# A decoder step on one core: cached keys turned by VectorE in 32x32 blocks, and even tiles projected into banks of their own

## The chip, the cores and the metric

The kernel runs on one core of a Trainium2 chip. The metric is the time of one execution on the device, in microseconds, as the median of three runs. Beside it stands one profiled execution, whose trace gives every instruction's start and duration on its engine: TensorE (PE, with its weight loads as PEld), VectorE (DVE), ScalarE (ACT), GpSimd (POOL), and SyncE (SP), which issues most DMAs.

## The reference, cut to what matters

One layer of a hybrid decoder is applied to a prompt of 16 + 1024 tokens and to 8 samples of 8 new tokens each, D_MODEL = 1024, all in fp32. Both go through a common input projection, attention with a forget gate (8 heads of 64), a state-space group and a pooling group; then an output projection, LayerNorm, a mixture of 16 experts of which each token uses 2, and another LayerNorm. The change touches the samples' attention over the cache, the output projection beside it, and the experts' weights:

```python
k_past = cache_k[page_table, l].reshape(bs, past_len, N_HEADS, HEAD_DIM)   # 8 samples, 2 pages of 128 tokens each
...
K = jnp.concatenate([k_past.astype(k.dtype), k], axis=1)
s = jnp.einsum('bqhd,bkhd->bhqk', q, K) * SCALE        # plus the gates' cumulative sums and the mask
pr = jax.nn.softmax(jnp.where(mask, s, NEG_INF), axis=-1)
...
h = layer_norm(ALPHA * x + mix @ w_out, ln1_g, ln1_b)
...
w_sel = jnp.take_along_axis(aff, idx, axis=-1)         # idx: the 2 chosen experts
w_sel = w_sel / w_sel.sum(-1, keepdims=True)
```

The scores contract over the head dimension, but the cache comes with tokens on partitions, so each page of keys has to be turned before TensorE can use it.

## The kernel before, in words

Each engine has its own hand-written program, and the engines meet at semaphores; nothing is planned by a scheduler. Three phases come one after the other, each closed by a barrier of all engines. The first projects and scans the state-space part. The second (about 205 to 493 us) is the prompt's attention: four pairs of heads `i`, nine query tiles `t` each; while pair `i` is worked on, the keys and queries of pair `i + 1` are projected in six units `u`, and `projected` copies them out of PSUM on VectorE. A unit's last columns are the samples' new keys and queries, which go to `ks_T` and `qs_T`. At the end of this phase SP loads the first samples' cache pages and the stream `h_all`, and the phase doesn't end until they have landed.

The third phase begins at about 495 us. Up to about 667 us it walks over nine tiles `t` of 128 tokens (t = 8 holds the 64 sample rows). For each tile TensorE runs `project` in four quarters: 16 matrix products of 128 x 512, each of which shows as two records, so that a quarter has 8 records; two quarters sum into one bank of 512 columns. VectorE's `residual` (L2917) adds the stream, and `measure`, `scale_shift` and `gained` do the LayerNorm with ScalarE (`deviation`, `centre`). TensorE's `turn` transposes the finished rows (L2266), ScalarE's `x_turned` copies them, `route_parts` and `route` make the router's logits, `shift_logits` completes them on VectorE. GpSimd adds the LayerNorm's shift (L2862). In three batches of tiles VectorE then runs `choose` (the two experts of each token), `weights` (their weights) and, one tile later, `slots` (the row of the expert's buffer), and GpSimd scatters the rows.

Woven into these tiles is the attention of the samples over the cache, two samples `d` to a pair of tiles. In the even tile TensorE turns the keys (`turn_keys`, L2324: two halves of the pair, eight 128x128 transposes each, into banks 6 and 7), ScalarE's `keys` copies them into `kT`, `new_keys` on VectorE appends the new tokens' keys, and `scores` runs at the end of the tile. In the odd tile follow maxima, exponentials, `turn_probabilities`, `weigh`, `turn_outputs` and the copies of `outputs`, again through banks 6 and 7. All tiles but the last project into banks 0 and 1, so a tile's first quarter waits for the residual of the tile before (`s_res`).

Queues: SP issues the key pages of the next pair (`load_keys`) as soon as the pair's keys are turned, then its values, and after `s_uc` reaches 4 the experts' weights. GpSimd issues the scatters. Behind the tiles, from about 667 to 912 us, TensorE runs the experts, and a last LayerNorm closes the kernel.

The order that TensorE is given in an odd and an even tile (t >= 1), before:

```python
if t % 2 == 0:
    turn_keys(d, 0)
turn(t - 1)
project(t, 0)
...
route_parts(t - 1)
if t % 2 == 0:
    turn_keys(d, 1)
project(t, 1)
...
route(t - 1)
project(t, 2)
...
project(t, 3)
if t % 2 == 0:
    scores(d)
```

Of the kernel before, what the change touches and what calls it, by code (L numbers as in the profile page):

```python
# [26 lines left out]
P = 128  # L27
# [68 lines left out]
def hybrid_step(nc, A, O):  # L96

    ctx = ExitStack()
    with ctx:
# [1110 lines left out]

        with phase() as (mem, block):
# [178 lines left out]
            def _(sp):  # L1390
# [58 lines left out]
                for i in range(2):  # L1449
                    for j in range(NPAGE):  # L1450
                        sp.dma_start(kc[:, i, j, :], ck[bass.ds(page(sp, i, j), 1), :, :]
                                     .rearrange("a p n -> p (a n)")).then_inc(s_kv, 16)
                        sp.dma_start(vc[:, i, j, :], cv[bass.ds(page(sp, i, j), 1), :, :]
                                     .rearrange("a p n -> p (a n)")).then_inc(s_kv, 16)
# [10 lines left out]
                sp.wait_ge(s_kv, 16 * 4 * NPAGE)  # L1465
# [205 lines left out]
            def _(dve):  # L1671
# [44 lines left out]
                def projected(i, u):  # L1716
# [3 lines left out]
                    if u < 3:  # L1720
                        if pn < cn:
                            V.tensor_copy(ks_T[:, i, :], b[:, pn:cn])
                        ins = V.tensor_copy(kT[i % 2][:, c0:c0 + cn], b[:, 0:cn])
                    else:
                        if pn < cn:
                            V.tensor_scalar(qs_T[:, i, :], b[:, pn:cn], SCALE, None, ALU.mult)
# [80 lines left out]
        with phase() as (mem, block):  # L1807
# [28 lines left out]
            qdiag = qbd.rearrange("p (b a n) -> p a b n", b=BS, n=80)  # L1836
# [116 lines left out]
            B_HT, B_LG, B_SC, B_K, B_PT, B_OUT = 2, 4, 5, (6, 7), 6, 7  # L1953
# [6 lines left out]
            s_kt = sem("d_keys_turned")  # L1960
            s_kc = sem("d_keys_copied")
# [271 lines left out]
            def _(pe):  # L2233
                T = nc.tensor

                def project(t, quarter, part_=slice(0, 4)):

                    if quarter == 0:
                        if t == NT - 1:
                            pe.wait_ge(s_uc, 4)  # L2240
                        elif t >= 1:
                            pe.wait_ge(s_res, t)
# [68 lines left out]
                def turn_keys(d, i):  # L2311

                    if d >= 1:
                        pe.wait_ge(s_k[i], 32 * d)
                    for c in range(2):
                        if i == 1:
                            pe.wait_ge(s_kc, 4 * d + c + 1)
                        elif d >= 1 and c == 0:
                            pe.wait_ge(s_uc, d)
                        elif d >= 1:  # L2320
                            pe.wait_ge(s_wo, d)
                        for a in (2 * c, 2 * c + 1):
                            for j in range(NPAGE):
                                last = T.transpose(bank[B_K[c]][:, ((a % 2) * 2 + j) * P:((a % 2) * 2 + j + 1) * P],  # L2324
                                                   kc[:, i, j, a * P:(a + 1) * P], ident[:, :])
                        last.then_inc(s_kt, 1)

                def scores(d):
                    pe.wait_ge(s_q, d + 1)
                    pe.wait_ge(s_kc, 4 * d + 4)  # L2330
# [7 lines left out]
                    for n in range(7):  # L2338
                        for i in range(2):
                            b = 2 * d + i  # L2340
                            rows, at = slice(64 * i, 64 * i + 64), (0, 64 * i)
                            if n < 4:
                                T.matmul(z[rows, 0:NK], qbd[:, b * 320 + 64 * n:b * 320 + 64 * n + 64], kT[:, i, n, :],  # L2343
# [134 lines left out]
                for t in range(NT - 2):  # L2478
                    d = t // 2
                    if t % 2 == 0:  # L2480
                        turn_keys(d, 0)
                    if t >= 1:
                        turn(t - 1)
                    project(t, 0)
                    if t % 2:
                        turn_probabilities(d)
                    if t >= 1:
                        route_parts(t - 1)
                    if t % 2 == 0:
# [824 lines left out]
```

## Time and profile before

| | |
|---|---|
| median of 3 runs | 967.84 us (966.95 to 969.17) |
| profiled execution | 967.7 us, span of its instructions 966.0 us |
| mean granted TensorE clock | 0.988 |
| TensorE busy | 897.4 us, 93% |
| VectorE busy | 437.1 us, 45% |
| ScalarE busy | 316.4 us, 33% |
| GpSimd busy | 212.8 us, 22% |

The span goes from the first to the last instruction; the device's time is 1.7 us longer. A busy share is a mean over the whole span. Matmuls overlap their neighbours, so a busy TensorE is not one at its peak. A granted clock of 1.00 is 2.4 GHz, 0.50 is 1.2 GHz.

### The profile page before, as it was taken

Reading aid. Unit: us, or ns where it says so; the run is one execution under the profiler, and the core shown is the slowest. Engines: PE = TensorE matmul, PEld = TensorE weight load, DVE = VectorE, ACT = ScalarE, POOL = GpSimd, SP = SyncE. Lnnn points to the kernel's source line nnn. Section 1 sums busy time; section 2 is a strip of 40 time slices with the busy share of each in tenths; the row PEclk is TensorE's granted clock in tenths of the full one; section 3 lists DMA queues with packets and bytes.
Section 4 is the critical chain, followed back from the end, with each engine's and each line's share of the span. In section 5 each row is a group of like instructions: output and inputs, shape, how many; then the busy total and the mean of one; then the engine's idle time right before and its main releaser. Section 6 shows DMA issues by size and latency. Waiting matters only on the chain. (4 is left out here: it accounts for less than half of the span.)

```text
span 966.0 us, 13978 instructions
## 1 busy us (share of the span) xinstructions
PE 897.4 (93%) x5135; PEld 570.3 (59%) x5135; DVE 437.1 (45%) x1303; ACT 316.4 (33%) x649; POOL 212.8 (22%) x297
## 2 busy tenths in 40 slices
PE   5899999999999999999889999999898999999975
PEld 5655645555566655556564545445686887877521
DVE  5589789812344444344643242776600000001157
ACT  6751515622233233234522333423212121121312
POOL 3079000002102145771120000152100000000065
PEclk9999999999999999999999999999999999999998
DMA  9450000363994015331940211148898978977285
GB/s 238 140 208 1 2 0 1 110 225 68 412 426 124 27 45 163 145 110 65 331 155 33 78 45 44 46 195 338 328 330 310 325 298 272 386 228 279 89 337 218
DMA packets 63679, 173.25 MB, mean 179 GB/s; under 512 B 17416, under 2 KB 26687, under 8 KB 58103
## 3 DMA queue, kind: packets, MB, share of 16 engines
q1 hardware_dynamic: 55143, 141.64, 41.7%
q0 software_dynamic: 8368, 30.41, 8.8%
q8 instruction: 43, 0.70, 0.3%
q10 hardware_dynamic: 96, 0.26, 0.1%
q14 instruction: 29, 0.24, 0.1%
HBM read 113.24 MB, written 59.11 MB: 178 GB/s over the span
## 5 line engine op out<-in xcount | busy, mean ns | idle before, releaser
L1496 PE MATMUL banks<-xT,arena 128*128 128x384 f32 (+1 forms) x384 | 123.9, 478 | 6.0 <-DVE mx L1707 4.1
L2254 PE MATMUL banks<-arena,mixT 128*128 128x512 f32 x256 | 116.7, 601 | 0.0
L1496 PEld LDWEIGHTS banks<-xT,arena 128*128 128x128 f32 x384 | 71.5, 190 | 57.0 <-DVE mx L1707 10.8
L1615 ACT ACTIVATE arena<-arena,mx 128x128 f32<-128x128 f32 (+8 forms) x72 | 58.6, 814 | 77.1 <-DVE mx L1707 76.6
L2428 PEld LDWEIGHTS banks<-mixT,arena 128*128 128x128 f32 x576 | 79.2, 194 | 6.8 <-issue 6.7
L2428 PE MATMUL banks<-mixT,arena 128*128 128x160 f32 (+1 forms) x576 | 81.1, 302 | 0.8 <-issue 0.8
L2254 PEld LDWEIGHTS banks<-arena,mixT 128*128 128x128 f32 x256 | 46.8, 192 | 49.3 <-issue 49.3
L2894 POOL DMA_INDIRECT arena<-y_park,slot_s x17 | 16.1, 948 | 232.4 <-DMA y_park<-arena 227.5
L535 PE MATMUL banks<-mixT,xT 128*128 128x512 f32 x144 | 62.7, 594 | 0.0
L2428 PEld LDWEIGHTS banks<-mixT,v_tok 128*128 128x128 f32 x448 | 60.3, 190 | 3.1 <-issue 3.1
L2428 PE MATMUL banks<-mixT,v_tok 128*128 128x160 f32 (+1 forms) x448 | 61.1, 296 | 0.0
L2458 PE MATMUL banks<-arena,mixT 128*128 128x512 f32 x128 | 57.2, 592 | 0.0
L1378 POOL TENSOR_TENSOR diag<-arena,causal 128x128 f32<-128x128 f32 (+1 forms) x72 | 30.0, 432 | 123.3 <-DVE mx L1707 118.4
L1527 PE MATMUL banks<-ident,arena 128*128 128x128 f32 (+1 forms) x360 | 47.8, 265 | 7.9 <-ACT arena L1615 2.9
L3194 DVE COPY arena<-banks 128x512 f32<-128x512 f32 x20 | 13.8, 692 | 88.6 <-PE banks L2458 64.0
L462 POOL COPY arena<-arena 32x96 f32<-32x96 f32 (+1 forms) x96 | 42.8, 446 | 47.0 <-DMA x_park<-arena 43.0
L3171 DVE TENSOR_TENSOR mixT<-mixT,banks 128x320 f32<-128x320 f32 (+1 forms) x16 | 7.7, 480 | 98.6 <-PE banks L2428 98.6
L494 PE MATMUL banks<-xT,v_tok 128*128 128x384 f32 (+1 forms) x160 | 50.8, 473 | 1.2 <-issue 1.2
L1527 PEld LDWEIGHTS banks<-ident,arena 128*128 128x128 f32 (+1 forms) x360 | 36.5, 139 | 24.9 <-issue 9.9
L1516 PE MATMUL banks<-arena 64*128 64x512 f32 (+5 forms) x240 | 49.2, 512 | 1.6 <-DVE mx L1707 1.6
L1707 DVE CUSTOM_DVE_ANT_0 arena<-banks,arena 128x512 f32<-128x512 f32 (+4 forms) x64 | 36.1, 587 | 29.1 <-PE banks L1516 29.1
L2862 POOL TENSOR_TENSOR xT<-xT,gb 128x1024 f32<-128x1024 f32 x8 | 19.8, 2476 | 129.3 <-DVE xT L2943 129.3
(434 smaller groups left out, 1374.3 us busy)
## 6 DMA issues: line engine op xcount, KB each, us to landing
arena<-in_w_down SPq DMA_DIRECT2D x16, 1024.0 KB, 8.4
arena<-in_w_gate SPq DMA_DIRECT2D x9, 1024.0 KB, 7.5
arena<-in_w_up SPq DMA_DIRECT2D x9, 1024.0 KB, 9.9
x_slots<-xT SPq DMA_DIRECT2D x4, 2048.0 KB, 13.8
y_park<-xT SPq DMA_DIRECT2D x4, 2048.0 KB, 30.6
y_park<-arena SPq DMA_DIRECT2D x16, 512.0 KB, 4.7
v_tok<-in_w_gate SPq DMA_DIRECT2D x7, 1024.0 KB, 6.5
v_tok<-in_w_up SPq DMA_DIRECT2D x7, 1024.0 KB, 6.3
```

Of the source, the lines that this page charges most:

```text
L462: last = G.tensor_copy(U4[32 * j:32 * j + 32, 4 * m + q, c0:c1], uT[32 * q:32 * q + 32, m, L * c0:L * c1].rearrange("p (c j) -> p c j", j= ...
L494: last = T.matmul(bank[2 + n % 2][:, 0:cn], w[:, k, m * P:(m + 1) * P], xT[:, k, c0:c0 + cn], start=(k == 0), stop=(k == KD - 1))
L535: last = T.matmul(bank[t % 2][:, :], xT[:, k, t * P:(t + 1) * P], w_v[:, k, :], start=(k == 0), stop=(k == KD - 1))
L1378: G.tensor_tensor(diag[:, n % 4, 0:w], nb[i % 2][:, h, t * P:t * P + w], causal[:, META:META + w], ALU.add).then_inc(s_dg, 1)
L1496: last = T.matmul(b[:, 0:cn], w[:, k, :], xT[:, k, c0:c0 + cn], start=(k == 0), stop=(k == KD - 1))
L1516: T.matmul(b[0:nq(t), 0:w], qT[i % 2][r, t * P:t * P + nq(t)], kT[i % 2][r, c0:c0 + w], start=True, stop=True).then_inc(s_ring, 1)
L1527: last = T.transpose(b[0:w, j * q:(j + 1) * q], sc[(NT * i + t) % 2][h][0:q, kb * P:kb * P + w], ident[0:q, 0:q])
L1615: S.activation(row, row, ACT.Exp, bias=mx[0:q, 2 * t + h, len(parts(t)) - 1:len(parts(t))], scale=-1.0, accum_out=lsum[0:q, 2 * t + h:2 * ...
L1707: ins = V.tensor_tensor_reduce(sc[(NT * i + t) % 2][h][0:q, k0:k0 + kn], b[0:q, k0 - c0:k0 - c0 + kn], row, -1.0, 3.0e38 if first else mx[ ...
L2254: last = T.matmul(bank[half], mixT[:, k, META + t * P:META + (t + 1) * P], w_oh[half][:, k, :], start=(k == 0), stop=(k == KD - 1))
L2428: last = T.matmul(bank[gu_bank(e) + which][:, CAP * j:CAP * j + n], w[:, k * DE + j * P:k * DE + (j + 1) * P], xall[:, e % 5, k, 0:n], sta ...
L2458: last = T.matmul(bank[out_bank(out_no(e)) + half], hid[e % 6][:, j, 0:MAIN], w_dn[e % 5][:, j * D + 512 * half:j * D + 512 * half + 512], ...
```

## The change

Four things are done together.

1. The cached keys are no longer turned by TensorE. A page is loaded by four DMAs instead of one, so that the columns of a pair of heads `c` stand on the 32 partitions 32c to 32c + 31, and VectorE turns each sample's two pages with one `transpose` of 32x32 blocks (128 partitions x 1024 elements), straight into `kT`. ScalarE's `keys` leaves. The contraction of `scores` then runs over 32 dimensions of four head pairs at a time instead of 128 dimensions of one pair; `qheads` and the copies to `ks_T` and `qs_T` follow that order.
2. Even tiles project into banks 6 and 7, odd tiles into 0 and 1. The wait for `s_res` ahead of `project` leaves; an even tile from t = 2 on waits for the copies of `outputs` instead. An even tile begins with its own first quarter, and the turning of the tile before comes behind it.
3. `new_keys(0)` stands behind the two products that make the router's tables (`w_rg`, `w_rb`) instead of ahead of them.
4. `weights` runs once for all nine tiles, behind `hidden(0)`, instead of batch by batch.

```diff
+        def load_key_page(sp, d, i, j, signal):
+            keys = ck[bass.ds(page(sp, 2 * d + i, j), 1), :, :].rearrange("a (g r) n -> r (a g) n", r=32)
+            for c in range(4):
+                sp.dma_start(kc[32 * c:32 * c + 32, i, j, :].rearrange("p (g n) -> p g n", g=4),
+                             keys[:, :, P * c:P * (c + 1)]).then_inc(signal, 16)
...
                     if u < 3:
                         if pn < cn:
-                            V.tensor_copy(ks_T[:, i, :], b[:, pn:cn])
+                            for a in range(4):
+                                V.tensor_copy(ks_T[32 * i:32 * i + 32, a, :], b[32 * a:32 * a + 32, pn:cn])
...
                 def load_keys(d):
-                    sp.wait_ge(s_kt, 4 * d)
                     for i in range(2):
+                        sp.wait_ge(s_kc, 2 * d - 1 + i)
                         for j in range(NPAGE):
-                            sp.dma_start(kc[:, i, j, :], ck[bass.ds(page(sp, 2 * d + i, j), 1), :, :]
-                                         .rearrange("a p n -> p (a n)")).then_inc(s_k[i], 16)
+                            load_key_page(sp, d, i, j, s_k[i])
...
-                    if quarter == 0:
-                        if t == NT - 1:
-                            pe.wait_ge(s_uc, 4)
-                        elif t >= 1:
-                            pe.wait_ge(s_res, t)
+                    if quarter == 0 and part_.start == 0 and t >= 2 and t % 2 == 0:
+                        pe.wait_ge(s_uc, t // 2)
...
-                            last = T.matmul(bank[half], mixT[:, k, META + t * P:META + (t + 1) * P],
+                            last = T.matmul(bank[(0 if t % 2 else 6) + half], mixT[:, k, META + t * P:META + (t + 1) * P],
...
                 for t in range(NT - 2):
                     d = t // 2
+                    if t % 2:
...
+                    else:
+                        project(t, 0)
+                        if t == 0:
+                            project(t, 1)
+                            gain_sums()
+                        else:
+                            turn(t - 1)
+                            project(t, 1, slice(0, 2))
+                            route_parts(t - 1)
+                            project(t, 1, slice(2, 4))
+                            route(t - 1)
+                        project(t, 2)
+                        project(t, 3)
                         scores(d)
...
                 def new_keys(d):
                     if d >= 1:
                         dve.wait_ge(s_sc, d)
+                    for i in range(2):
+                        if d >= 1:
+                            dve.wait_ge(s_k[i], 128 * d)
+                        V.transpose(kT[:, i, :, 0:PAST].rearrange("p a (m n) -> p m a n", n=32),
+                                    kc[:, i, :, :].rearrange("p j (g a n) -> p (j g) a n", g=4, a=4)).then_inc(s_kc, 1)
...
-                for half in range(2):
-                    V.tensor_copy(qdiag[64 * half:64 * half + 64, :, :, TS * half:TS * half + TS],
-                                  qs_T[64 * half:64 * half + 64, :, :].rearrange("p a (b n) -> p a b n", b=BS))
+                for c in range(4):
+                    for h in range(2):
+                        at = 2 * TS * c + TS * h
+                        V.tensor_copy(qheads[32 * c:32 * c + 32, h, :, :, at:at + TS],
+                                      qs_T[32 * c:32 * c + 32, 2 * h:2 * h + 2, :].rearrange("p a (b n) -> p b a n", b=BS))
...
-                new_keys(0)
                 V.tensor_tensor(w_rg[:, :, 0:E], w_r[:, :, :], gcol[:, 0, :].unsqueeze(2).to_broadcast([P, KD, E]),
                                 ALU.mult).then_inc(s_gk, 1)
                 V.tensor_tensor(w_rb, w_r[:, :, :], gcol[:, 1, :].unsqueeze(2).to_broadcast([P, KD, E]),
                                 ALU.mult).then_inc(s_gk, 1)
+                new_keys(0)
                 dve.wait_ge(s_gs, 1)
...
                     if t == 5:
                         choose(0)
-                        weights(0)
...
                     if t == 6:
                         choose(1)
-                        weights(1)
...
                 hidden(0)
-                weights(2)
-                weights(3)
+                weights()
```

## Rows read from the trace of the kernel before

**Rows 1.** The page: busy time, share of the span, instructions.

```profile
PE 897.4 (93%) x5135; PEld 570.3 (59%) x5135; DVE 437.1 (45%) x1303; ACT 316.4 (33%) x649; POOL 212.8 (22%) x297
```

**Rows 2.** Chain that ended last, tile 0: start, us, what.

```profile
495.29 1.88 PE banks L2324 x8
497.17 4.30 PE banks L2254 x8
501.47 0.87 PE banks L2324 x8
```

**Rows 3.** The same chain, from tile 5's last quarters to tile 7.

```profile
613.45 3.50 PE banks L2254 x8
616.97 1.23 DVE xT L2917
618.25 1.09 PE banks L2266 x8
...
623.36 1.02 PE banks L2324 x8
624.38 3.44 PE banks L2254 x8
...
634.91 1.93 PE banks L2343 x16
...
637.73 1.02 PE banks L2266 x8
...
643.61 1.80 PE banks L2254 x4
```

**Rows 4.** Waits of TensorE, 495 to 700: us in total, times, longest.

```profile
PE banks L2266 <- DVE xT L2917: 1.3, 3, 0.4
```

**Rows 5.** Windows: length, busy by engine, PEclk, DMA share, GB/s.

```profile
497.25:498.25 1.00, 1.00 (x2) 0.39 (x2) 0.00 (x0) 0.55 (x1) 1.00 (x6) 0.50 1.03 340
684.00:685.00 1.00, 1.00 (x6) 1.00 (x6) 0.86 (x5) 0.00 (x0) 0.00 (x0) 0.50 1.00 418
728.90:730.00 1.10, 1.03 (x9) 1.03 (x10) 0.00 (x0) 0.28 (x1) 0.00 (x0) 1.00 1.04 428
```

**Rows 6.** VectorE's timeline, third phase's start: start, us, [idle before <-releaser].

```profile
499.12 0.66 DVE L3093 COPY v_tok<-qs_T 64x256 f32<-64x256 f32 x2 [5.63 <-POOL arena L2833]
...
501.60 0.67 DVE L3103 COPY v_tok<-par 128x1024 f32<-128x1024 f32 x1
...
502.50 0.27 DVE L3108 TENSOR_TENSOR w_rb<-w_r,gcol 128x128 f32<-128x128 f32 x1
```

**Rows 7.** VectorE's timeline in tiles 5 and 6.

```profile
614.19 0.86 DVE L2982 COPY mixT<-banks 64x16 f32<-64x16 f32 x8
...
623.34 1.23 DVE L2943 TENSOR_TENSOR xT<-xT,gb 128x1024 f32<-128x1024 f32 x1 [1.31 <-ACT xT L2656]
...
625.66 1.41 DVE L2987 TENSOR_TENSOR arena<-arena 128x64 f32<-128x64 f32 x1
...
634.78 0.22 DVE L2987 TENSOR_TENSOR arena<-arena 128x64 f32<-128x64 f32 x1
...
635.89 1.22 DVE L2917 SCALAR_TENSOR_TENSOR xT<-xT,banks 128x1024 f32<-128x1024 f32 x1
```

**Rows 8.** GpSimd's timeline in tile 6.

```profile
624.64 2.34 POOL L2862 TENSOR_TENSOR xT<-xT,gb 128x1024 f32<-128x1024 f32 x1 [18.07 <-DVE xT L2943]
```

**Rows 9.** TensorE's timeline, behind two idle stretches of the expert stage.

```profile
681.96 0.37 PE L2302 MATMUL banks<-arena,v_tok 128*128 128x16 f32 x2 [2.57 <-DVE arena L3037]
...
728.97 1.16 PE L2419 MATMUL banks<-ident,arena 128*128 128x128 f32 x8 [2.42 <-DMA arena<-x_slots]
```

**Rows 10.** VectorE's timeline, first queries of the attention phase.

```profile
233.99 0.23 DVE L1726 TENSOR_SCALAR qs_T<-banks 128x64 f32<-128x64 f32 x1 [3.96 <-PE banks L1496]
```

**Rows 11.** SP's timeline, its last issue in the attention phase.

```profile
469.39 0.59 SPq L1459 DMA_DIRECT2D xT<-x_park  x1
```

**Rows 12.** Waits of SP, 380 to 700: us in total, times, longest.

```profile
SPq L1466 <- DMA xT<-x_park: 11.6, 1, 11.6
```

More of the change, by code:

```diff
@@ L1450, in _ @@
                     for j in range(NPAGE):
-                        sp.dma_start(kc[:, i, j, :], ck[bass.ds(page(sp, i, j), 1), :, :]
-                                     .rearrange("a p n -> p (a n)")).then_inc(s_kv, 16)
+                        load_key_page(sp, 0, i, j, s_kv)
                         sp.dma_start(vc[:, i, j, :], cv[bass.ds(page(sp, i, j), 1), :, :]
@@ L1725, in projected @@
                         if pn < cn:
-                            V.tensor_scalar(qs_T[:, i, :], b[:, pn:cn], SCALE, None, ALU.mult)
+                            for a in range(4):
+                                V.tensor_scalar(qs_T[32 * i:32 * i + 32, a, :], b[32 * a:32 * a + 32, pn:cn], SCALE, None,
+                                                ALU.mult)
                         ins = V.tensor_scalar(qT[i % 2][:, c0:c0 + cn], b[:, 0:cn], SCALE, None, ALU.mult)
@@ L2309, in ranks @@
                     last.then_inc(s_rk, 1)
[L2311 to L2326, printed above, removed]
                 def scores(d):
                     pe.wait_ge(s_q, d + 1)
-                    pe.wait_ge(s_kc, 4 * d + 4)
+                    pe.wait_ge(s_kc, 2 * d + 2)
                     if d == 0:
@@ L2675, in take_logits @@
                     S.activation(el[:, t, :], shift_l[:, t, :], ACT.Exp, scale=-1.0).then_inc(s_lc, 1)
-                def keys(d, i):
-                    if d >= 1:
-                        act.wait_ge(s_sc, d)
-                    for c in range(2):
-                        act.wait_ge(s_kt, 4 * d + 2 * i + c + 1)
-                        S.copy(kT[:, i, 2 * c:2 * c + 2, 0:PAST],
-                               bank[B_K[c]][:, :].rearrange("p (a n) -> p a n", a=2)).then_inc(s_kc, 1)
                 for t in range(NT):
                     d, dec = t // 2, t < BS
-                    if dec and t % 2 == 0:
-                        keys(d, 0)
                     if t >= 1:
@@ L2700, in _ @@
                         take_parts(t - 1)
-                    if dec and t % 2 == 0:
-                        keys(d, 1)
-                    elif dec:
+                    if dec and t % 2:
                         if t == NT - 2:
@@ L2916, in residual @@
                     dve.wait_ge(s_mm, t + 1)
-                    V.scalar_tensor_tensor(h_all[:, t, :], h_all[:, t, :], ALPHA, duo[0][:, :], ALU.mult, ALU.add).then_inc(s_res, 1)
+                    V.scalar_tensor_tensor(h_all[:, t, :], h_all[:, t, :], ALPHA, duo[0 if t % 2 else 3][:, :], ALU.mult,
+                                           ALU.add).then_inc(s_res, 1)
                 def residual_samples():
@@ L3037, in choose, with weights @@
                     V.tensor_tensor(both[:, ts, :], sel[:, ts, 0, :], sel[:, ts, 1, :], ALU.add).then_inc(s_both, 1)
-                def weights(b):
-                    t0, t1 = BATCH[b]
-                    n = t1 - t0
-                    ts = slice(t0, t1)
+                def weights():
+                    n = NT
+                    ts = slice(0, NT)
                     tt(scr[:, ts, :, :], sel[:, ts, :, :], aff[:, ts, :].unsqueeze(2).to_broadcast([P, n, 2, E]), ALU.mult)
```

36 lines of the change are left out of this document (11 added, 25 removed).

## The prediction

> **What bounds the kernel now.** The page's busy times come first: TensorE is busy 93% of the span, VectorE 45% [rows 1]. That is a mean over unlike stages, so the stage that the change rewrites is read by itself: the output projection with the sample attention in it, about 495 to 660 us, where the chain of work that ended last runs through TensorE almost alone. In the chain of tile 0 the reader is to see two lots of eight key transposes, 1.88 and 0.87 us [rows 2]. In the chain of tile 6 (tiles 2 and 4 have the same pattern) there is a hop to VectorE: the projection of tile 5 ends at 616.95, VectorE adds the residual (L2917) until 618.20, and only then TensorE turns h (L2266, 618.25). The first key transposes hide under that hop; the second, 1.02 us, stand in the chain [rows 3]. In the tiles the waits list has TensorE wait for nothing but that residual, three times, 1.3 us in all [rows 4]. So TensorE's order sets the time, and what leaves that order is a gain as long as VectorE, which takes the work over, isn't late.
>
> **The change part by part.**
>
> *Tile 0.* The key transposes go: 1.88 + 0.87 us. But the phase starts at half clock: the granted clock reads 0.50 there, the 1.2 GHz level [rows 5]. At full clock eight transposes take 1.02 and the projection's 4.30 would be 3.44 [rows 3]. That surplus of 1.7 now falls on the projection alone, so 1.9 us are saved, not 2.75. TensorE reaches the gain sums at 495.3 + 2 x 3.44 + 1.7 = 503.9. They wait for VectorE's router tables, finished at 502.77 [rows 6]. Before them stand two copies for the query diagonal, 0.66 together; they become eight smaller ones. Nearest rows: 0.33 each for 64x256 (2.6 in all), 0.11 each for 64x16 [rows 6, 7]. I take 0.23, 1.8 in all; less the 0.1 of the new-key copy, now behind the tables, the tables end near 503.8 to 504.6. Wait: 0.3 (0 to 0.8). **Tile 0: -1.6.**
>
> *What a VectorE transpose costs* no row shows. One covers 128 x 1024 elements. Bounds: 0.67 for a 128x1024 copy [rows 6], below; above, 32 blocks of 32 columns at 0.11 each, the step of the smallest copies [rows 7], 3.5. I take the 1.23 of the 128x1024 product with gain (L2943) [rows 7], 1.14 from start to start, so 2.3 for the two: both stream 1024 elements with one result each. The Trainium skill ("VectorE: DVE Perf Modes", Rules for kernel authors) speaks against the move: a 128x128 transpose belongs on TensorE if PSUM will do as its destination. By the same page's 311 ns for a 128x128 bf16 block (The three transpose paths) the pair would be 16 x 0.311 = 5.0 us, an estimate, and the time 2.7 us longer than mine; no run here shows it yet.
>
> *Tiles 2 and 4.* The even tile has its own banks, so it starts at once. The hop (616.95 to 618.25, 1.3 us) and the second transposes (1.02) leave; the second quarter is cut in two halves of 1.80 instead of one of 3.44 (+0.16), and one more switch costs 0.1 [rows 3]. From end of the last tile to the scores: 634.91 - 616.95 = 17.96 becomes 15.9. The chain residual, turn, centre, gain on VectorE is now ruled by the later turning: gain followed turning's start by 5.09 (618.25 to 623.34), so it begins 3.5 + 5.1 = 8.6 into the tile and ends at 9.7; with the transposes and the copy the keys are there at 12.2, before the scores at 15.9. Cover left: 3.7 us. ScalarE's four copies per pair just leave. **-2.05 each, -4.1.**
>
> *Tile 6* is different, because behind the keys VectorE has slots(0), choose(1) and then residual(6), which TensorE's next step, turn(6), waits for. Before, residual(6) started 18.92 us after residual(5) (616.97 to 635.89) and ended 0.6 before TensorE came (637.73) [rows 3, 7]. Now: gain comes 2.2 later (8.6 instead of 6.4); the transposes add 2.3; the first batch of slots no longer sits out GpSimd's add, where a 128x64 product took 1.41 instead of 0.22 [rows 7, 8], about -1.0 since the small copy waits a little; weights(1) leaves, 634.78 to 635.89, -1.1 [rows 7]. 18.9 + 2.2 + 2.3 - 1.0 - 1.1 = 21.3, and with the residual's 1.22 turn(6) can start 22.55 into the tile. TensorE is there at 15.9 + 2.82 (scores, 634.91 to 637.73) = 18.7. It stalls 3.8 us. Tile 6 with its scores goes from 20.78 to 22.55: **+1.8**, where 2.05 had been saved in the others. Scores(3) also wait for slots(0): 15.2 against 15.9, just covered.
>
> *The clock.* A wait of 2.57 us up to 681.96 was followed by half clock (0.50 at 684 to 685), one of 2.42 up to 728.97 was not (1.00) [rows 5, 9]. 3.8 us without matmuls lies on the side of those that lost the clock. Price by tile 0's rows: **+1.7** (0 if it holds).
>
> *Attention phase.* Four narrow copies in place of one, eight times: 24 more. All on the path they would be 24 x 0.23 = 5.5 [rows 10]; but VectorE idles 3.96 us ahead of the first pair, and in the later six other work of TensorE lies between. Only at the very first scores is nothing else at hand: **+0.3**. The key loads become 16 issues instead of 4. SP issued its last load at 469.39, waited 11.6 us for its data, to 481.6 [rows 11, 12], and the next phase began at 495.3; twelve issues more at 0.4 to 0.6 are 5 to 7 us, inside those 13. In the projection phase a pair's 16 issues have a whole tile pair, some 40 us, until VectorE asks for the keys; SP's value loads behind them wait for the weighting of the pair before anyway.
>
> *Weights for all tiles at once.* What it takes away at t=5 stands ahead of a copy that TensorE reaches later, and at the end five instructions replace ten, while TensorE is in expert 1's matmuls: 0, and if that cover were gone, half a microsecond of gain.
>
> Behind turn(6) everything hangs on it as before, so the shift goes to the end. Sum: -1.6 - 4.1 + 1.8 + 1.7 + 0.3 = -1.9. The profiled execution took 967.7 (0.1 under the median of the three runs), so **965.8 us**.
>
> **The rivals.**
>
> *The clock holds* during the stall (for: the wait of 2.42; against: that of 2.57): 964.1.
>
> *GpSimd holds the transposes off.* GpSimd's add starts 0.2 after the gain ends and lasts 2.34 [rows 8]; products with both inputs in SBUF do wait for it (1.41). If the second transpose did too, residual(6) would be 2.3 later: 968.1. Against: a transpose reads one tensor. The Trainium skill ("SBUF — State Buffer", SBUF: two separate sides) has the rule: one lock on a shared port pair, which VectorE takes with two SBUF inputs or in a two-port mode. The trace agrees for the product (1.41); for a transpose no run here shows it yet.
>
> *A transpose at some 2.3 us* (half the rate assumed): 2.2 more at tile 6, about 968.0.
>
> *Slower: each transpose pays by the block*, 3.5 us. Then the keys end at 9.7 + 7.1 = 16.8 in tiles 2 and 4, 0.9 behind TensorE, and residual(6) is 4.7 later: 965.8 + 1.8 + 4.7 = 972.3. Against 965.8 the turning point is 2.0 more at tile 6, that is 2.2 us a transpose; past 3.1 us the kernel is slower by over 0.2%.
>
> *No stall at turn(6)*, VectorE's chain shorter than I read it: tile 6 saves 2.05 and keeps the clock: -1.6 - 6.15 + 0.3, 960.2. Against: the chain had only 0.6 us to spare before.
>
> **How the numbers follow.** Forecast 0.45 (its own range 964.9 to 966.8), clock holds 0.22, GpSimd 0.10, half rate 0.11, by the block 0.08, no stall 0.04. A measurement of this kernel can tell about 0.2% (1.9 us) from no change: faster is below 965.9, slower above 969.8. Faster: 0.25 of the forecast's 0.45, 0.21 of the next and the 0.04, 0.50. Slower: the 0.08 and 0.02 of tails. Same: 0.40. The range leaves out the two outer cases and thin tails: 963.4 to 968.7.
>
> **What would show it.** In the profile after: no L2324 group; two VectorE transposes per even tile at 1.1 to 1.3 us; from the end of an odd tile's projection to the scores 15.9 us at tiles 2 and 4; at tile 6 TensorE waiting nearly 4 us for L2917 ahead of turn(6), and a granted clock near 0.5 behind it; the gain sums waiting under 1 us for VectorE; the phase's start still near 495.5. It would be wrong if the transposes' mean is far from 1.2, if the wait at turn(6) isn't there, or if the matmuls behind it keep full clock; and the shift must pass the expert stage undiminished, where two of TensorE's waits end on DMA.

## The result, and the profile after

The changed kernel takes 962.02 us (median of 20 executions, 958.54 to 967.48), the kernel before beside it 967.37 (20 executions, 963.39 to 970.40). The ratio is 0.9952, 95% interval 0.9938 to 0.9966, which is 4.6 us (the two medians alone part by 5.4): faster, by more than the 1.9 forecast, and the median lies 1.4 us under the range. The ratios given here and below leave out two slow executions, one of weights_by_batch (2387.6 us) and one of keys_alone (1532.2 us). The profiled execution took 959.19 us with a span of 957.5, one of the quickest of the 20; its distance to the profile of before, 8.5 us, is therefore not the effect.

The page, busy times (answers to [rows 1]); TensorE has 64 instructions less, the key transposes:

```profile
PE 888.8 (93%) x5071; PEld 562.0 (59%) x5071; DVE 449.6 (47%) x1326; ACT 307.6 (32%) x633; POOL 212.6 (22%) x297
```

The chain that ended last, tile 0, then tiles 5 to 7 (answers to [rows 2, 3]): start, us, what.

```profile
493.96 8.80 PE banks L2258 x16
502.76 0.43 PE banks L2277 x2
503.20 0.22 PE banks L2279 x2
503.42 6.87 PE banks L2258 x16
510.29 1.93 PE banks L2330 x16
...
606.10 6.92 PE banks L2258 x16
...
619.03 2.36 DVE arena L2937 x2
...
630.53 1.23 DVE xT L2893
...
631.80 1.97 PE banks L2270 x8
633.76 3.96 PE banks L2258 x8
```

In tile 0 nothing stands between the projection and the gain sums (L2277, L2279). In tile 6 the chain has left TensorE: it runs through VectorE's transposes (L2937) and the work behind them to residual(6) (L2893), and turn(6) (L2270) waits for that. TensorE's own timeline there, its waits from 495 to 700 us, and windows of the clock at the phase's start, behind the stall and behind the last rank counts (answers to [rows 4, 5, 9]):

```profile
625.35 2.00 PE L2330 MATMUL banks<-arena,v_tok 128*64 128x264 f32 x16
...
627.95 0.28 PE L2339 MATMUL banks<-arena,v_tok 64*64 64x8 f32 x4
631.80 1.97 PE L2270 MATMUL banks<-ident,xT 128*128 128x128 f32 x8 [3.56 <-DVE xT L2893]
...
677.16 0.37 PE L2306 MATMUL banks<-arena,v_tok 128*128 128x16 f32 x2 [2.57 <-DVE arena L3019]
...
721.83 1.27 PE L2406 MATMUL banks<-ident,arena 128*128 128x128 f32 x8 [0.53 <-DMA arena<-x_slots]
```

```profile
PE banks L2270 <- DVE xT L2893: 3.6, 1, 3.6
PE banks L2306 <- DVE arena L3019: 2.6, 1, 2.6
```

```profile
495.50:496.50 1.00, 1.00 (x2) 0.34 (x1) 0.00 (x0) 0.00 (x0) 1.00 (x2) 0.50 0.81 199
...
632.00:633.00 1.00, 1.00 (x6) 1.00 (x6) 0.08 (x1) 0.00 (x0) 0.69 (x2) 0.50 0.94 373
...
679.50:680.50 1.00, 1.00 (x7) 1.00 (x6) 0.86 (x5) 0.00 (x0) 0.00 (x0) 0.50 1.01 414
```

So the three waits for residuals are gone, one of 3.56 us has come, and turn(6) and the start of the projection behind it run at half clock: 1.97 and 3.96 us in place of 1.02 and 3.44 [rows 3].

VectorE at the first queries, at the phase's start and in tile 6 (answers to [rows 6, 7, 10]), and GpSimd's add in tile 6 (to [rows 8]):

```profile
233.41 0.91 DVE L1734 TENSOR_SCALAR qs_T<-banks 32x64 f32<-32x64 f32 x4 [3.96 <-PE banks L1502]
...
497.80 1.47 DVE L3076 COPY v_tok<-qs_T 32x128 f32<-32x128 f32 x8 [5.63 <-POOL arena L2809]
...
501.97 0.27 DVE L3090 TENSOR_TENSOR w_rb<-w_r,gcol 128x128 f32<-128x128 f32 x1
502.17 2.35 DVE L2937 STREAM_TRANSPOSE arena<-arena 128x1024 f32<-128x1024 f32 x2
...
617.88 1.23 DVE L2920 TENSOR_TENSOR xT<-xT,gb 128x1024 f32<-128x1024 f32 x1 [1.31 <-ACT xT L2644]
619.03 2.36 DVE L2937 STREAM_TRANSPOSE arena<-arena 128x1024 f32<-128x1024 f32 x2
...
622.58 0.22 DVE L2969 TENSOR_TENSOR arena<-arena 128x64 f32<-128x64 f32 x1
...
630.53 1.22 DVE L2893 SCALAR_TENSOR_TENSOR xT<-xT,banks 128x1024 f32<-128x1024 f32 x1
```

```profile
619.19 2.36 POOL L2838 TENSOR_TENSOR xT<-xT,gb 128x1024 f32<-128x1024 f32 x1 [19.97 <-DVE xT L2920]
```

A pair of transposes takes 2.36 us (2.3 forecast), the eight copies for the query diagonal 1.47 (1.8 forecast), the narrow copies 0.23 each, and residual(6) starts 20.91 us behind residual(5) at 609.62 (21.3 forecast). SP's last load in the attention phase is issued 5.1 us later than before, at 474.45 us (answers to [rows 11, 12]). The wait for its data is as long as before, 11.2 us against 11.6, and the phase ends no later, so the twelve further key issues are hidden:

```profile
474.45 0.60 SPq L1465 DMA_DIRECT2D xT<-x_park  x1
...
SPq L1472 <- DMA xT<-x_park: 11.2, 1, 11.2
```

**All profiles in one table.** Each row is one profiled execution, cut by TensorE's instructions. Columns, in us: A from the phase's first instruction to the first scores; B from there to the third scores (tiles 1 to 4); C from there to turn(6); D from turn(6) to the last prompt projection (L2253); E from there to the last rank counts; then A to E together, and from the last rank counts to the end. The ratio is that of the timed executions to before.

| kernel | A | B | C | D | E | A to E | to the end | ratio |
|---|---|---|---|---|---|---|---|---|
| before | 17.94 | 80.77 | 43.66 | 20.77 | 23.54 | 186.7 | 284.0 | |
| before_again | 19.07 | 80.77 | 43.66 | 20.77 | 25.62 | 189.9 | 285.2 | 1.0020 |
| before_third | 17.95 | 80.77 | 43.66 | 20.77 | 23.53 | 186.7 | 281.3 | |
| before_fourth | 18.95 | 80.77 | 43.66 | 20.78 | 23.52 | 187.7 | 280.6 | |
| after | 16.25 | 76.44 | 45.14 | 21.84 | 23.53 | 183.2 | 280.3 | 0.9952 |
| after_again | 16.10 | 76.44 | 45.15 | 22.13 | 23.52 | 183.3 | 280.6 | 0.9956 |
| after_third | 16.25 | 76.44 | 45.15 | 21.79 | 23.52 | 183.2 | 281.0 | |
| after_fourth | 16.25 | 76.44 | 45.15 | 22.02 | 23.53 | 183.4 | 280.8 | |
| keys_early | 16.25 | 76.44 | 43.95 | 22.13 | 23.53 | 182.3 | 280.7 | 0.9944 |
| weights_by_batch | 16.25 | 76.43 | 46.27 | 23.24 | 23.53 | 185.7 | 281.8 | 0.9988 |
| one_bank | 16.25 | 79.11 | 43.27 | 20.78 | 23.53 | 182.9 | 286.3 | 0.9947 |
| keys_first | 20.14 | 76.45 | 45.15 | 23.28 | 23.52 | 188.5 | 282.3 | 0.9992 |
| filled_stall | 16.25 | 76.44 | 48.49 | 20.72 | 23.53 | 185.4 | 283.2 | 0.9977 |
| filled_short | 16.25 | 76.44 | 45.16 | 20.77 | 23.53 | 182.2 | 281.9 | 0.9947 |
| before_weights_once | 18.95 | 80.77 | 43.66 | 20.77 | 23.54 | 187.7 | 280.6 | 1.0001 |
| keys_alone | 20.17 | 79.11 | 44.38 | 20.77 | 23.53 | 188.0 | 282.7 | 1.0002 |
| fill7 | 16.25 | 76.44 | 45.14 | 17.41 | 26.68 | 181.9 | 282.3 | 0.9935 |
| early_fill7 | 16.10 | 76.44 | 45.05 | 17.36 | 25.82 | 180.8 | 284.9 | 0.9931 |

The sum A to E carries the result: 187.7 on the mean of the five profiles with before's tiles (the first four and before_weights_once), 183.3 on the four of after, 4.4 us less, against 4.6 timed.

### The profile page after: what moved, and what is told of

Its sections match the earlier page's. It is cut to its first block and busy times, and to the rows that moved or that the text cites. A ratio compares the mean times of both kernels' runs of the same rounds, so it can differ in the third digit from the quotient of the medians.

```text
span 957.5 us, 13990 instructions
## 1 busy us (share of the span) xinstructions
PE 888.8 (93%) x5071; PEld 562.0 (59%) x5071; DVE 449.6 (47%) x1326; ACT 307.6 (32%) x633; POOL 212.6 (22%) x297
## 5 line engine op out<-in xcount | busy, mean ns | idle before, releaser
L2870 POOL DMA_INDIRECT arena<-y_park,slot_s x17 | 16.1, 950 | 228.6 <-DMA y_park<-arena 223.7
```

## The experiments

**The same two kernels again.** The first pair of profiles parts by 3.7 us behind the last rank counts. Is that the change? No edit; each kernel is run three times more, the last two for a single execution each.

> The kernel before once more, as a further profile. Two theories of the 3.7 us that the profiles of before and after part by behind the last rank counts (677.16 against 681.96 us there, 8.5 us at the end). Systematic: the transfers of the token rows come relatively earlier in the changed kernel, so this profile again shows TensorE waiting some 4 to 5 us on transfers in the expert stage, and the expert stage is as long as before within 1 us. Variation: the stretch from the rank counts to the end differs between two profiles of the same kernel by 2 us or more, and the waits on transfers with it.

> The changed kernel once more, as a further profile. Systematic: waits on transfers in the expert stage under 1 us again, and the stretch from the last rank counts to the end some 3 to 4 us shorter than that of the kernel before beside it. Variation: some of these 3.7 us come back, and the two kernels part by about the 4.8 us that they differ by at the rank counts (ratio 0.995). Ahead of the third phase: the start of the third phase 0.7 us sooner than before if the turned keys help the attention phase, within 0.5 us of it if that was variation.

> The kernel before, another profile. Theory (in the kernel before, TensorE works through the whole of its half clock behind the break at the start of the third phase, in the changed kernel the wait for the router tables takes part of it up): the first scores 18 to 19.2 us behind the first instruction of the third phase, by the length of the stretch at 0.50. From the last rank counts to the end 275 to 286 us, anywhere in what was seen so far. Rival (a property of the executions): under 17.5 us here or over 17.5 us in a profile of the changed kernel.

> The changed kernel, another profile. Theory: 16.2 to 16.4 us from the first instruction of the third phase to the first scores whether the clock falls there or not; a stall of 3.56 us ahead of turn(6); the last rank counts 473.7 us behind the start of the attention phase within 0.5. From there to the end 279 to 286 us. Rival: over 17.5 us in tile 0, or an expert stage that is shorter than every one of the kernel before.

> The kernel before, another profile: as for the third, tile 0 between 18 and 19.2 us, the last rank counts 477.6 to 479.6 us behind the start of the attention phase.

> The changed kernel, another profile: as for the third, tile 0 between 16.2 and 16.4 us, the last rank counts 473.2 to 474.2 us behind the start of the attention phase.

Measured: 968.16 us for before_again (ratio 1.0020, 0.9995 to 1.0045), 961.44 for after_again (0.9956, 0.9937 to 0.9976); the single executions took 964.13 and 967.02 (before), 964.54 and 961.62 (after). From the last rank counts to the end, before takes 280.6 to 285.2, after 280.3 to 281.0: the ranges meet, and kernels with after's code there take up to 286.3. TensorE's waits on x_slots there, 4.4 us in the first profile of before and 0.5 in that of after, are 1.2 us in the fourth of before and 1.8 in the third of after. That gap was variation, not the change.

The attention phase takes 289.7 to 291.3 us in before, 290.5, 290.5 and 290.7 in after; the third profile of after took 294.2, with the clock at 0.50 from about 411 to 417 us. On the means that is no difference, but two things cancel in it. In three of the four profiles of before the clock also fell at about 239 us, in two of the thirteen profiles of changed kernels too. Where it didn't fall in this phase, the phase took 289.7 and 289.9 us with before's code there (before_again, before_weights_once) and 290.1 to 290.7 with after's.

Column A is different in kind. Before takes 17.9 or some 19.0 us, after 16.1 to 16.3 always. The chains of tile 0 in before_again and in after_again:

```profile
494.22 1.94 PE banks L2324 x8
496.16 5.37 PE banks L2254 x8
501.53 0.87 PE banks L2324 x8
```

```profile
503.42 0.20 DVE w_rg L3088
503.62 0.21 DVE w_rb L3090
503.83 0.14 issue
503.96 0.67 PE banks L2277 x2
```

In before, the matmuls at half clock carry the chain, and the clock stays down longer in one execution than in another: the first eight projection matmuls took 4.30 us in the profile the prediction used [rows 2], 5.37 here. In after_again the clock did not fall at all, the projection took 7.11 us, and TensorE waited 1.30 us for VectorE's tables (w_rb, L3090) instead.

The tables end 8.28 us into the phase in after and in after_again alike. In after, where the clock fell, TensorE comes to the gain sums 0.4 us behind them, 8.64 us into the phase; in after_again it begins at 8.41, when they are ready. The two rows, first after's (phase from 493.96), then after_again's (from 495.55):

```profile
502.60 0.59 PE L2277 MATMUL banks<-w_rg,arena 128*128 128x256 f32 x2
```

```profile
503.96 0.67 PE L2277 MATMUL banks<-w_rg,arena 128*128 128x256 f32 x2 [1.30 <-DVE w_rb L3090]
```

So of the 1.7 us lost at half clock only 0.2 show in the changed kernel's tile 0; without the loss TensorE would wait for the tables.

In before the loss comes in two sizes. In two of the five profiles with its tile 0 the clock fell 0.1 to 0.6 us into the phase and was back by 4.0. In the other three it had fallen 1.1 to 1.4 us ahead of the first instruction, in the break, and was back only at 5.5 to 5.8:

```profile
495.50:496.50 1.00, 0.00 (x0) 0.00 (x0) 0.00 (x0) 0.00 (x0) 0.00 (x0) 0.53 0.00 0
...
500.50:501.50 1.00, 1.00 (x3) 0.48 (x2) 0.71 (x3) 0.00 (x0) 0.80 (x4) 0.50 1.04 393
```

These are windows of before_fourth, whose phase begins at 496.93 us; the clock reads 0.53 in the first and 0.50 in the second. In the thirteen profiles of kernels that begin the phase with the projection, the clock never fell ahead of it: eleven have the shorter loss, two (after_again, early_fill7) none. So after's tile 0 is 1.7 us shorter than before's with the shorter loss and 2.8 shorter than with the longer. Whether the change itself does away with the longer loss, no run here shows.

**Keys turned one tile sooner.**

```
-                    elif dec:
-                        new_keys(d)
...
                         outputs(d)
+                        if d < 3:
+                            new_keys(d + 1)
```

> The changed kernel with the cached keys of tiles 2, 4 and 6 turned one tile sooner, in VectorE's 2.6 to 3.0 us of idle time behind the outputs of tiles 1, 3 and 5. Theory (the keys on VectorE make residual(6) late, TensorE stalls at turn(6) for 3.56 us and its clock falls behind that): the stall falls to about 0.9 us, turn(6) and the projection behind it run at 1.0 and 3.4 us in place of 1.97 and 3.96, and the start of the last prompt projection moves up by 2.6 (stall) to 4.1 us (stall and clock); the time falls by 2.5 to 4, ratio to the changed kernel about 0.996. Rival (the expert stage waits for transfers anyway, which start with the counts and not with TensorE): gained at the last projection, given back in waits on transfers behind the rank counts, time within 1 us of the changed kernel.

960.98 us, ratio 0.9944 (0.9920 to 0.9968), not distinguishable from after. The stall fell to 2.37 us, not 0.9; the clock fell behind it as before. VectorE's and TensorE's rows in tile 6:

```profile
622.30 1.52 DVE L2969 TENSOR_TENSOR arena<-arena 128x64 f32<-128x64 f32 x1
```

```profile
632.81 1.56 PE L2270 MATMUL banks<-ident,xT 128*128 128x128 f32 x8 [2.37 <-DVE xT L2893]
```

With the transposes out of the way, the 128x64 comparison of the slot tables (two inputs in SBUF) sits out GpSimd's add again: 1.52 us here, to 623.82, where the add ends at 623.75; 0.22 in after. Of the 2.65 us of transposes and copy that left, that hold took back 1.3, and residual(6) starts 19.71 us behind residual(5), 1.2 sooner than in after.

**Weights batch by batch.**

```
                         choose(0)
+                        weights(0)
...
                         choose(1)
+                        weights(1)
...
                 hidden(0)
-                weights()
+                weights(2)
+                weights(3)
```

> The changed kernel with the chosen experts' weights worked out batch by batch again (part 4 undone): weights(0) stands in tile 5 ahead of the outputs, weights(1) in tile 6 ahead of residual(6). Theory (whatever VectorE does in tile 6 ahead of residual(6) sets turn(6)): the stall at turn(6) grows from 3.56 to about 4.6 us, the time by 1 us. Rival (prediction: the weights cost nothing where they stand): no difference in the stall, time within 0.3 us.

965.33 us, 0.9988 (0.9964 to 1.0012): the gain is nearly all gone. TensorE's rows:

```profile
634.16 1.97 PE L2270 MATMUL banks<-ident,xT 128*128 128x128 f32 x8 [4.69 <-DVE xT L2893]
635.92 5.57 PE L2258 MATMUL banks<-arena,mixT 128*128 128x512 f32 x8
```

A to E is 2.4 us longer than in after: 1.13 of it is the longer stall, the rest a projection that stayed at half clock longer (5.57 us instead of 4.17 in the same view of after). That longer half clock need not come from the longer stall. In keys_first (below) the stall at turn(6) is after's 3.56 us, and column D is as long, 23.28:

```profile
637.02 1.97 PE L2270 MATMUL banks<-ident,xT 128*128 128x128 f32 x8 [3.56 <-DVE xT L2893]
638.78 5.60 PE L2258 MATMUL banks<-arena,mixT 128*128 128x512 f32 x8
```

So 1.1 us are the weights' by the rows, and one profile can't say whose the other 1.3 are. Part 4 by itself on the kernel before, the reverse edit:

> The kernel before with the chosen experts' weights worked out once for all tiles behind the first hidden product (part 4 alone). Theory: nothing in the tiles, where TensorE's scores end 0.6 us behind residual(6) anyway, and the same expert stage as before: time within 0.5 us. Rival (part 4 brings what the expert stage gained): the stretch from the third turn of rows to the fourth expert's down projection falls from 62.0 to about 59 us, time 3 us less.

```
-                        weights(0)
...
-                        weights(1)
...
-                weights(2)
-                weights(3)
+                weights()
```

1.0001 (0.9978 to 1.0024): nothing, as forecast. What the part is worth depends on whether VectorE is late.

**One part undone: banks, then the first keys.**

```
-                    if quarter == 0 and part_.start == 0 and t >= 2 and t % 2 == 0:
-                        pe.wait_ge(s_uc, t // 2)
+                    if quarter == 0:
...
+                        elif t >= 1:
+                            pe.wait_ge(s_res, t)
...
-                            last = T.matmul(bank[(0 if t % 2 else 6) + half], mixT[:, k, META + t * P:META + (t + 1) * P],
+                            last = T.matmul(bank[half], mixT[:, k, META + t * P:META + (t + 1) * P],
...
                     d = t // 2
+                    if t >= 1:
+                        turn(t - 1)
+                    project(t, 0)
                     if t % 2:
-                        turn(t - 1)
-                        project(t, 0)
                         turn_probabilities(d)
...
-                    V.scalar_tensor_tensor(h_all[:, t, :], h_all[:, t, :], ALPHA, duo[0 if t % 2 else 3][:, :], ALU.mult,
+                    V.scalar_tensor_tensor(h_all[:, t, :], h_all[:, t, :], ALPHA, duo[0][:, :], ALU.mult,
```

> The changed kernel with the even tiles' projections put back into the first two banks and TensorE's old order in the tiles (the turn of the tile before ahead of the projection), the keys still turned by VectorE: part 2 undone alone. Theory: without key transposes on TensorE the residual of the odd tile (1.22 us, with its hand-over about 1.3 us) has no cover at the start of tiles 2, 4 and 6, so tiles 2 and 4 are 1.3 us longer each, tile 6 about the same, since its turn comes sooner and VectorE's chain with it: 2 to 3 us slower than the changed kernel. Rival (the banks do nothing, the keys all): within 0.5 us. For the expert stage: if its 3 us come from the new way in which keys are loaded or turned, it keeps them here (58.8 us from the third turn of rows to the fourth expert's down projection, against 62.0 before); if they come from what TensorE's order gives, they go.

963.40 us, 0.9947 (0.9927 to 0.9966): the same as after, not 2 to 3 us slower. Tiles 1 to 4 lose 2.67 us (column B), but turn(5) stands ahead of the projection, VectorE's chain for tile 6 starts sooner, the stall shrinks to 0.37 us and the clock stays up (20.78 in column D). TensorE's waits, 490 to 700 us:

```profile
PE banks L2273 <- DVE xT L2891: 4.3, 4, 1.3
```

Three waits of 1.3 us and one of 0.4 cost no more than the one of 3.56 with the half clock behind it. The expert stage was longer here than in any other profile (286.3 us to the end).

Now the first keys ahead of the router tables again:

```
-                new_keys(0)
                 dve.wait_ge(s_gs, 1)
...
+                new_keys(0)
                 V.tensor_tensor(w_rg[:, :, 0:E], w_r[:, :, :], gcol[:, 0, :].unsqueeze(2).to_broadcast([P, KD, E]),
```

> The changed kernel with the first keys turned ahead of the two router tables again (part 3 undone). Theory: the tables end 2.65 us later, 2.1 us after TensorE is ready for the gain sums, so the third phase starts its scores 2.1 us later and all behind it, ratio to the changed kernel 1.002. Rival: the projection behind the gain sums has slack and the time stays within 0.5 us.

966.51 us, 0.9992 (0.9975 to 1.0010), worse than either theory. TensorE's rows at the gain sums:

```profile
506.04 0.97 PE L2277 MATMUL banks<-w_rg,arena 128*128 128x256 f32 x2 [1.97 <-DVE w_rb L3091]
506.81 0.63 PE L2279 MATMUL banks<-w_rb,arena 128*128 128x128 f32 x2
507.24 8.25 PE L2258 MATMUL banks<-arena,mixT 128*128 128x512 f32 x16
```

The wait is the 2 us foreseen; the clock falls behind it (the projection takes 8.25 us, 7.03 at full clock in after_again, and the gain sums are slower too), which costs 1.9 more: 3.9 in column A. Column D adds the 1.3 us shown above.

**Part 1 alone.** Parts 2, 3 and 4 undone together: the edits of one_bank, keys_first and weights_by_batch.

> The kernel before with part 1 alone: the keys turned by VectorE, but the even tiles in the first two banks, the first keys ahead of the router tables and the weights batch by batch. Theory (the undone parts add up at the start of the last prompt projection, counted from the start of the attention phase: 450.2 us in the changed kernel, 0.9 for the banks, 3.8 for the first keys, 1.1 for the weights and 1.2 for the clock behind a stall of 1.5 us): 457 us there against 454.2 before, and about 3 us slower than before in the end. Rival (taking the key transposes from TensorE is the gain and the rest is trimming): 450 to 452 us there and 2 to 4 us faster than before.

966.46 us, 1.0002 (0.9977 to 1.0028). Turning the keys on VectorE, by itself, gives nothing: the waits (2.0 us at the gain sums, with half clock behind it, and up to 1.5 at residuals) eat what TensorE is spared. Parts 2 to 4 without part 1 were not run.

**Work in the stall.** Projection matmuls into a free bank, whose results are overwritten, eight of them and then four.

```
                 t = NT - 2
+                for k in range(8):
+                    T.matmul(bank[0], mixT[:, k, META + t * P:META + (t + 1) * P], w_oh[0][:, k, :], start=True, stop=True)
                 turn(t - 1)
```

> The changed kernel with eight projection matmuls more, whose results are overwritten, on TensorE between the last scores and turn(6): 3.4 us of work at full clock in a stall of 3.56 us. Theory (the clock falls because TensorE stalls there, and this costs 1.1 to 1.5 us): turn(6) starts when it did, runs in 1.0 us in place of 1.6 to 2.0, and the last prompt projection starts 1.1 to 1.5 us sooner, the time with it. Rival (what is gained there is given back in waits for transfers in the expert stage, or the clock falls anyway): the time within 0.5 us.

> The changed kernel with four projection matmuls more (3.4 us, overwritten later) on TensorE between the last scores and turn(6), where it stalls for 3.56 us. The run with eight of them took 6.9 us there and so pushed turn(6) back by 3.3 us, but the stretch from turn(6) to the last prompt projection fell to 20.7 from 21.8 and 22.1 us. Theory: turn(6) starts as in the changed kernel, the stretch behind it takes 20.7 to 20.8 us, and the time falls by 1.1 to 1.4 us. Rival (given back behind, or lost elsewhere): the time within 0.5 us of the changed kernel or above it.

Eight took 6.9 us, twice what I had written (the chain counts two instructions for each product of these fp32 matrices, so its 3.44 us for x8 are four products), and turn(6) came 3.3 us late: 965.18 us, 0.9977 (0.9960 to 0.9994). Four fit:

```profile
636.87 1.09 PE L2270 MATMUL banks<-ident,xT 128*128 128x128 f32 x8
637.80 3.60 PE L2258 MATMUL banks<-arena,mixT 128*128 128x512 f32 x8
```

Turn(6) starts when it did, at full clock, and column D falls to 20.77, as before the change. So the clock's part of the stall is 1.0 to 1.4 us at the last projection. The time, 962.16 us (0.9947, 0.9926 to 0.9968), can't confirm it: against after_again the ratio moved by 0.9 us, well inside its interval.

**TensorE's other order in tile 7.**

```
                 t = NT - 2
+                project(t, 0)
                 turn(t - 1)
-                project(t, 0)
+                project(t, 1, slice(0, 2))
                 route_parts(t - 1)
...
+                project(t, 3)
                 ranks(2)
-                project(t, 3)
```

The second run has the edit of keys_early as well.

> The changed kernel with TensorE's work in tile 7 in another order: the first quarter of its projection (3.4 us) ahead of turn(6), the rest between the steps that wait for other engines, and the third rank counts behind the last quarter. Theory (the stall before turn(6) is idle time into which work can go, and the shift it gives reaches the end): no wait before turn(6), the last prompt projection 3 to 4.5 us sooner than in the changed kernel (445.7 to 447.2 us from the start of the attention phase, against 450.2), the time 957 to 959 us. Rival (VectorE, which now runs through tiles 6 and 7 without a pause, is late next, at the outputs and residual(7)): the stall comes back there and the last projection moves by under 1.5 us.

> Both: the keys of tiles 2, 4 and 6 turned one tile sooner and TensorE's other order in tile 7. Theory: residual(6) is 1.2 us sooner (as measured with the keys alone turned sooner), which has no effect where TensorE has the projection to do, but maxima, gained and the turned probabilities of tile 7 come sooner too: 0 to 1 us better than the other order alone, 956.5 to 958.5 us. Rival: nothing beyond the other order, since VectorE's choice of experts in tile 7 sets the outputs.

961.28 us, 0.9935 (0.9914 to 0.9956), and 960.59 us, 0.9931 (0.9911 to 0.9952). The last projection came 4.4 us sooner, as the theory had it, and 3.2 of them were given back ahead of the last rank counts, at a place neither theory named. TensorE's rows of fill7:

```profile
662.88 1.16 PE L2406 MATMUL banks<-ident,mixT 128*128 128x128 f32 x8 [2.85 <-DMA mixT<-x_slots]
...
677.40 0.37 PE L2306 MATMUL banks<-arena,v_tok 128*128 128x16 f32 x2 [1.87 <-DVE arena L3020]
```

TensorE now arrives ahead of the first expert's token rows, waits 2.85 us for them, and the clock falls behind that wait. By their ratios these two are the quickest versions run, but the intervals overlap after's.

## Why the prediction was wrong

Most steps held and the sum did not: -1.9 forecast, -4.6 timed, and every term that was off was off on the same side. The step that failed most is the one in tile 0 that took the half clock of one profile for the kernel's. By the means of the table:

- **Tile 0: -1.6.** Measured -2.4 (18.57 to 16.21). I took the 1.7 us lost at half clock in the base profile as the same in every execution of the kernel before. In three of the five profiles with before's tile 0 it was 1.0 to 1.1 us more; the base profile's 17.94 is 0.6 under the mean, and that is 0.6 of the 0.8 missed. Against the base profile itself the term was good: 16.34 forecast, 16.21 measured. The tables ended at 8.28 us into the phase, not at 8.5 to 9.3, so the gain sums did not wait for them where the clock fell.
- **Tiles 2 and 4: -4.1.** Measured -4.3. The keys, at 2.36 us a pair, are under cover there, as foreseen.
- **Tile 6: +1.8.** Measured +1.5: the stall is 3.56 us (3.8 forecast), for the reason given.
- **The clock behind the stall: +1.7.** Measured +1.2 (20.77 to 21.79 to 22.13). The price of tile 0 was not that of this place: in the first profile the turn and the projection lose 1.5 us, and tile 7 gives 0.4 back ahead of the last projection. Without the fall, the two kernels with a filled stall show 20.7 to 20.8. In keys_first, with the same stall, the price was 2.5.
- **Attention phase: +0.3.** 0 on the means, leaving out the third profile of after. Among the profiles without a fall of the clock there it is some 0.5, so the term may be right, and before's falls at 239 us hide it.
- **Tile 8, no term.** One of the five profiles of before waited 1.7 us for transfers there, 0.4 on the mean.
- **Weights: 0.** Right for the kernel before. In the changed one A to E was 2.4 longer with them; the term for tile 6 had 1.1 of that, the stall, and the rest is half clock whose cause is open.

0.8 + 0.2 + 0.3 + 0.5 + 0.3 + 0.4 are 2.5 of the 2.7 missed. Of these, 0.6 in tile 0 and the 0.4 of tile 8 lie in the choice of the base profile: its A to E is 186.7, the mean of the five 187.7. The step "the shift goes to the end" held: over the table the ratio follows A to E one for one within 1.6 us (keys_first 188.5 and 0.9992, early_fill7 180.8 and 0.9931). My first reading of the pair of profiles, a gain of 3 us in the expert stage, fell with the repeats.

Of the rivals, the clock didn't hold, and the stall came; by the block and half rate are out at 2.36 us a pair of transposes. GpSimd doesn't hold the transposes off: the pair takes 2.36 us beside its add in after and 2.37 in keys_early, where no add runs. The Trainium skill ("SBUF — State Buffer", SBUF: two separate sides) has the lock for VectorE instructions with two inputs in SBUF, or in a two-port mode; the trace agrees for the comparison of the slot tables (1.52 against 0.22 us), and the transposes, one input each, were not delayed. The 5.0 us that the prediction estimated from the Trainium skill ("VectorE: DVE Perf Modes", The three transpose paths) are twice the 2.36 measured. The rule that a 128x128 transpose belongs on TensorE ("VectorE: DVE Perf Modes", Rules for kernel authors, the Trainium skill again) is about whole 128x128 transposes. The change turns blocks of 32x32, so the rule was read too widely as speaking against it, and that the move alone gained nothing (keys_alone, 1.0002) came from the waits.

A range worked out from rivals alone left no room for terms that err together. And 1.7 us of half clock in the base profile was read as a property of the kernel, where three more profiles would have shown two sizes of it.

## What to carry to other kernels

Price a wait of TensorE with the half clock behind it, do it per place, and give it a range: here the same stall of 3.56 us cost 1.0 to 1.4 us more behind it in four profiles and 2.5 in a fifth, and 1.97 us of new wait cost 3.9, while three waits of 1.3 us cost only themselves. Judge an edit by the stretch it touches over several profiles, since the stage behind it varied by more than the effect. An edit worth nothing alone (the weights, 1.0001) can matter once another edit makes its engine the late one: with the weights back in their old place the ratio was 0.9988 against 0.9956, though the two intervals overlap.

## What the runs showed of the hardware

- Behind a stall of 3.56 us the granted clock was 0.50 in all four profiles of after and in keys_first; behind waits of 1.97 and 1.99 us at the gain sums (keys_first, keys_alone) it was 0.50 too, though behind one of 2.42 us in the kernel before it had been 1.00 [rows 9], so the length of the wait alone doesn't decide; behind the break of 2.53 us ahead of the phase it was 0.50 in three profiles of after and 1.00 in after_again; behind waits of 0.4 to 1.5 us for residuals (one_bank, keys_alone) column D shows no loss.
- A VectorE transpose of 128x1024 in fp32 takes 1.22 us, a pair 2.36. The Trainium skill ("Vector Engine (DVE) Microarchitecture Reference", 3.8 The reshape front-end and per-opcode configuration) has it sustain one element per cycle and lane. The trace agrees in so far as the transpose takes as long as the product of the same width (1.23 us), and not a multiple of it.
- Executions of the kernel before spread by 7 to 12.5 us in each of four sessions (961.6 to 972.9 over 34 in one). Between the profiles, 186.7 to 189.9 for before in A to E and 280.3 to 286.3 for all behind it, the rows that differ are those at half clock and TensorE's waits for x_slots.
